# Gathering the key half and the value half of an expert row separately

## The edit

The gather of a tile is split in two: one indirect DMA from `u_tab` into the key half of the buffer, one from `v_tab` into the value half, each of 128 rows of 4 KB. The two tables are now two tensors. A key half is fetched when the dot product of the buffer's earlier tile is done (`dots`), a value half when TensorE has read the earlier one (`rows_used`). GpSimd issues the keys of pair `at` between the values of pair `at - 1`. TensorE waits for the value half through a semaphore of its own.

```diff
+        s_values = [ctx.enter_context(nc.semaphore(f"values{i}")) for i in range(ROWS_2)]
...
                 for jj in range(2):
-                    values = row(PLAN[at][jj][0])[:, D:2 * D]
+                    r, turn, _ = PLAN[at][jj]
+                    values = row(r)[:, D:2 * D]
+                    pe.wait_ge(s_values[r], 16 * (turn + 1))
                     pe.wait_ge(S["weights"], 2 * at + jj + 1)
...
-            def fetch(r, index):
-
-                gp.indirect_dma_start(row(r), None, t["experts"],
-                                      bass.IndirectOffsetOnAxis(ap=index, axis=0)).then_inc(s_row[r], 16)
+            def fetch(half, table, index, done):
+
+                gp.indirect_dma_start(half, None, table, bass.IndirectOffsetOnAxis(ap=index, axis=0)).then_inc(done, 16)
+
+            def number_of(at, jj):
+                b, half, m = place(at)
+                return idxs[:, 2 * m + jj:2 * m + jj + 1] if b is None else eid[:, b % TABLES, 2 * half + jj, m:m + 1]
+
+            def fetch_keys(at, jj):
+                r, _, earlier = PLAN[at][jj]
+                if earlier is not None:
+                    pool.wait_ge(S["dots"], earlier + 1)
+                fetch(row(r)[:, 0:D], t["u_tab"], number_of(at, jj), s_row[r])
+
+            def fetch_values(at, jj):
+                r, _, earlier = PLAN[at][jj]
+                if earlier is not None:
+                    pool.wait_ge(S["rows_used"], earlier + 1)
+                fetch(row(r)[:, D:2 * D], t["v_tab"], number_of(at, jj), s_values[r])
...
                 for jj in range(2):
-                    r, _, earlier = PLAN[at][jj]
-                    if earlier is not None:
-                        pool.wait_ge(S["rows_used"], earlier + 1)
-                    if b is None:
-                        fetch(r, idxs[:, 2 * m + jj:2 * m + jj + 1])
-                    else:
-                        fetch(r, eid[:, b % TABLES, 2 * half + jj, m:m + 1])
+                    fetch_keys(at, jj)
+                    if at > 0:
+                        fetch_values(at - 1, jj)
+            for jj in range(2):
+                fetch_values(NPAIRS - 1, jj)
...
-        "experts": np.concatenate([a["u_tab"][0], a["v_tab"][0]], 1),
+        "u_tab": a["u_tab"][0],
+        "v_tab": a["v_tab"][0],
```

## The program it belongs to

```python
act = jax.nn.gelu(jnp.einsum("tnd,td->tn", u_tab[eid], xb), approximate=False)
return jnp.einsum("tn,tnd->td", g * act, v_tab[eid])
```

## Where the time went without the edit

| what | before |
|---|---|
| time, median of 3 runs (lowest to highest) | 3195.67 us (3193.58 to 3197.49) |
| the profiled execution: its own time / its span | 3199.53 us / 3197.1 us |
| busy share: PE, DVE, ACT, POOL | 73%, 66%, 31%, 37% |
| DMA moved, mean rate over the span | 1240.01 MB, 388 GB/s |
| gathers issued by GpSimd (page, part 5 and the source view of line 1339) | 1032 |
| chain that ended last, by engine | DMA 40%, PE 25%, DVE 15% |

### One profiled run, no edit

The page is one execution under the profiler, slowest core; times in us unless marked ns, Lnnn a source line. Parts: engine busy times, 40 slices in busy tenths (PEclk is TensorE's granted clock), DMA queues, the critical chain, the costliest instruction groups (busy, mean ns, idle before and its releaser), DMA issues.

```text
span 3197.1 us, 29368 instructions
## 1 busy us (share of the span) xinstructions
PE 2347.2 (73%) x8956; PEld 933.2 (29%) x8956; DVE 2112.3 (66%) x5469; ACT 989.4 (31%) x2527; POOL 1181.1 (37%) x1068
## 2 busy tenths in 40 slices
PE   7998577988989557878888788656566665576665
PEld 5776242544555012332334334200000000010000
DVE  1535978797568987578654568995656556455554
ACT  1112233233332334242232433232323233223422
POOL 1001233433433444345343344554444434344432
PEclk9999787989989667988999989866666666576656
DMA  7545998999999999999999999999999999999997
GB/s 292 208 171 199 412 378 345 419 383 375 415 411 402 381 397 420 420 421 420 420 378 418 420 421 419 420 398 422 421 422 421 421 422 421 418 419 422 422 423 297
DMA packets 194125, 1240.01 MB, mean 388 GB/s; under 512 B 23760, under 2 KB 23760, under 8 KB 61872
## 3 DMA queue, kind: packets, MB, share of 16 engines
q0 software_dynamic: 149536, 1083.71, 82.1%
q1 hardware_dynamic: 44432, 154.44, 12.5%
HBM read 1229.02 MB, written 9.04 MB: 387 GB/s over the span
## 4 chain that ended last, share of the span: by engine, by line
DMA 40%; PE 25%; DVE 15%; issue 3%; ACT 2%; POOL 1%; ACTq 0%; POOLq 0%; DVEq 0%
DMA big<-in_experts,eid 31%; PE ps L631 14%; PE ps L969 7%; DMA more_rows<-in_experts,eid 7%; DVE big L1986 4%; PE ps L786 2%; DVE more_rows L1986 2%; DMA w<-in_experts,eid 1%; DVE eid_s L1743 1%; DMA big<-in_experts,idxs 1%; ACT wd L1270 1%; DVE arena L1500 1%; PE ps L825 1%; ACT wd L1272 1%; DVE big L1441 1%
## 5 line engine op out<-in xcount | busy, mean ns | idle before, releaser
L1339 POOL DMA_INDIRECT big<-in_experts,eid x637 | 713.4, 1120 | 1340.3 <-PE ps L969 991.7
L1986 DVE SCALAR_TENSOR_TENSOR big<-big,xr 128x1024 f32<-128x1024 f32 x637 | 770.6, 1223 | 467.1 <-DMA big<-in_experts,eid 455.7
L969 PE MATMUL ps<-big,wd 128*32 128x512 f32 x2548 | 753.8, 788 | 411.5 <-ACT wd L1272 403.9
L1270 ACT ACTIVATE wd<-mask,act 128x32 f32<-128x32 f32 x1024 | 327.8, 320 | 1637.6 <-DVE big L1986 989.8
L631 PE MATMUL ps<-big,wring 128*128 128x384 f32 (+2 forms) x1584 | 545.5, 495 | 15.3 <-DVE arena L1591 7.5
L1339 POOL DMA_INDIRECT more_rows<-in_experts,eid x315 | 370.4, 1176 | 503.4 <-PE ps L969 460.8
L969 PE MATMUL ps<-more_rows,wd 128*32 128x512 f32 x1260 | 376.3, 786 | 201.8 <-ACT wd L1272 200.8
L1986 DVE SCALAR_TENSOR_TENSOR more_rows<-more_rows,xr 128x1024 f32<-128x1024 f32 x315 | 380.9, 1223 | 213.0 <-DMA more_rows<-in_experts,eid 203.6
L631 PEld LDWEIGHTS ps<-big,wring 128*128 128x128 f32 x1584 | 300.1, 195 | 277.8 <-issue 93.2
L969 PEld LDWEIGHTS ps<-big,wd 128*32 128x32 f32 x2548 | 93.8, 121 | 964.7 <-ACT wd L1272 902.8
L1272 ACT ACTIVATE wd<-wd,gate 128x32 f32<-128x32 f32 x1024 | 329.1, 321 | 33.1
(11 more groups left out here) (290 smaller groups left out, 2076.8 us busy)
## 6 DMA issues: line engine op xcount, KB each, us to landing
wring<-in_w_in SPq DMA_DIRECT2D x67, 512.0 KB, 8.5
wring<-in_w_q SPq DMA_DIRECT2D x64, 512.0 KB, 8.3
big<-in_experts,eid POOLq DMA_INDIRECT x637, 18.8
wring<-in_w_ada SPq DMA_DIRECT2D x18, 512.0 KB, 5.0
big<-in_w_ada SPq DMA_DIRECT2D x16, 512.0 KB, 8.0
wring<-in_w_out SPq DMA_DIRECT2D x16, 512.0 KB, 9.2
xr<-in_w_ada SPq DMA_DIRECT2D x14, 512.0 KB, 4.2
wring<-in_w_v SPq DMA_DIRECT2D x11, 512.0 KB, 8.2
```

The lines of the kernel that those rows point to most:

```text
L969: mm = mmul(ps[QUAD * j:QUAD * (j + 1), half, :], wd[:, 2 * (at % 4) + jj, :], values[:, at_h], start=(m == 0), stop=(m == HALF - 1))
L1270: ac(wd[:, c + jj, :], mask[:], ACT.Gelu, scale=act[:, c + jj:c + jj + 1]).then_inc(S["gelu"], 1)
L1339: gp.indirect_dma_start(row(r), None, t["experts"], bass.IndirectOffsetOnAxis(ap=index, axis=0)).then_inc(s_row[r], 16)
L1986: v.scalar_tensor_tensor(out=row(r)[:, 0:D], in0=row(r)[:, 0:D], scalar=1.0, in1=x, op0=ALU.mult, op1=ALU.mult, accum_out=act[:, c:c + 1]) ...
```

## On the chip

The kernel now needs 4.0% more time.

| what | after | before |
|---|---|---|
| time, median | 3324.41 us (3321.33 to 3326.07, 4 runs) | 3196.58 us (4 runs) |
| ratio, 95% interval | 1.040 [1.0387, 1.0413] | |
| the profiled execution: its own time / its span | 3325.01 us / 3323.3 us | 3199.53 us / 3197.1 us |
| busy share: PE, DVE, ACT, POOL | 74%, 64%, 30%, 69% | 73%, 66%, 31%, 37% |
| DMA moved, mean rate | 1240.22 MB, 373 GB/s | 1240.01 MB, 388 GB/s |

The bytes are the same, and the 128 us are new time. Only GpSimd's share has changed much. These are the queues, the chain that ended last by engine, and the gathers' issues with their time to landing, from the page of the kernel after (parts 3, 4 and 6).

The account below looks back on a forecast made before the run. Transfers bound the kernel from 2000 to 3100 us at 417 to 421 GB/s; with second issues GpSimd becomes the limit by 82 + 25 + 35 = 142 us, taken as 125 us, for 3320 us, range 3235 to 3420.

Parts of the forecast that it names:

- The step that an issue costs by its 128 indices and not by its bytes: GpSimd's gather issues: work follows the 128 indices, so half gathers are no cheaper; 0.94 us of work and 0.30 us of issue.
- The forecast's way to a faster kernel: GpSimd's work falls with a gather's bytes and earlier key release lifts 401 GB/s to 420: about 30 us, 3165 us; faster 0.07.
- The sum by stretches: Gather loop by time stretch: two issues at mean duration plus 0.30 us per tile; GpSimd becomes the limit by 142 us.
- The terms of 35 and 25 us: GpSimd's issues: 1200 to 1640 us needs 475 instead of 440 us, 2500 to 3100 us needs 625 instead of 600.
- 385 of 400 us: GpSimd from 800 to 1200 us: two issues per tile need 385 of its 400 us, so the stretch stays as it is.
- The 142 us of the sum: GpSimd's loss, 82 + 25 + 35 us; taken as 125 us, some won back in gaps between the stretched issues.
- The step that 4 KB packets cost something on top: DMA queues: a smaller cost may come on top, as q1 with mostly 4 KB packets moved 386 GB/s, q0 with 8 KB 413.
- the mean of 1.13 us: GpSimd's gathers from 2000 to 2500 us before the change: 204 took 229.93 us of 500, 1.13 us each, read as slack.
- the earlier release of the key halves: Key half fetched once its dot product is done: cannot push a full queue above 421 GB/s, nothing of weight removed.

## Afterwards

### Why the prediction was right

The time came out at 3324.41 us, where 3320 us in a range of 3235 to 3420 was forecast, and for the reason given. That the two agree to 4 us is partly luck, as the sum below shows.

**The main cause: GpSimd cannot issue two gathers per tile as fast as the DMA engines move a tile.** Two issues take 2 x (1.11 + 0.30) = 2.82 us on the mean, and a tile of 1.05 MB needs 2.49 us of DMA at 421 GB/s. From 2000 to 2500 us GpSimd waited about half of the time for a free buffer before the change; after it, it was taken for 495 us of 500 and the gathers landed in 6.4 us in place of 22.5. Three runs show that this is what the time follows. The old kernel, with its single 8 KB gathers and GpSimd given memsets until it had as much to do as in the changed one (2845 us against 2846), took 3315.4 us. The changed kernel with its gathers cut to 62% of the bytes took 3402 us, and the old one with the same cut 2699 us. The change and the memsets differ by 9 us and their intervals overlap; as the memsets spread the load a little otherwise over the loop, those 9 us are not an exact price of all else.

**The step that an issue costs by its 128 indices and not by its bytes** held: the median issue was 938 ns with 8 KB rows and 940 ns with 4 KB rows. The forecast's way to a faster kernel, issues that shrink with the bytes, falls with it.

**The sum by stretches** was right in its largest term and off in the others, which make up for each other. It took, for the tiles of each stretch, two issues at the old mean plus two gaps, and set that against the time that the tiles had taken. Measured is how much later the same tile's gather (after: its value half) starts:

| stretch before the change | tiles | loss forecast | loss measured |
|---|---|---|---|
| 800 to 1200 us | 135 | 0 us | 24 us |
| 1200 to 1640 us | 157 | 35 us | 19 us |
| 1640 to 2000 us | 125 | not in the sum | 3 us |
| 2000 to 2500 us | 203 | 82 us | 76 us |
| 2500 to 3100 us | 231 | 25 us | 13 us |

The terms of 35 and 25 us came in at half; the 24 us of 800 to 1200 us were put at nothing, because 385 of 400 us were needed. In the changed kernel's own 800 to 1200 us GpSimd was taken for 372 us (256 issues of 295.48 us in all, and their gaps) and stood idle for the other 28, waiting for VectorE or TensorE to free a buffer: a need of 96% on the mean is no free 4%. The 142 us of the sum, taken as 125 because some would be won back, stand against 128 us; no row gave that deduction its size.

**The step that 4 KB packets cost something on top** was right in kind; its size stays open. It was read from two queues that moved 386 and 413 GB/s; the full queue of the gathers moves 409 GB/s with 4 KB rows and 421 with 8 KB rows. With VectorE's product replaced in both kernels by a reduction, so that issues are quicker and the queue is full for more of the time, the change costs 42 us, and part of that is still GpSimd, which is taken for 487 of 500 us from 2000 to 2500 us. While GpSimd sets the pace, as in the changed kernel, the two do not add up: the slower engines have time enough, and the change and the memsets, with 4 KB and with 8 KB rows, lie only 9 us apart.

**What the forecast took as given, without asking where it came from,** was the mean of 1.13 us where the shortest issue takes 0.94. That difference makes most of the loss, and it comes from VectorE: an issue that begins while VectorE multiplies two operands from SBUF ends 0.81 us after that product. With the product replaced by a reduction that reads one operand, 1.22 us long as well, the mean issue fell to 0.97 us and the changed kernel took 3228.7 us in place of 3324.4; the old one gained only 9 us by it. So 128 - 42 = 86 us of the loss hang on the product (42 us is what the change costs between the two kernels with the reduction). The reduction also leaves out the write of the product; that this is not the cause, the products with one operand in PSUM, TensorE's result memory, show: beside two-operand operations that read from there 0 of 73 issues were stretched, beside those on SBUF alone 1742 of 1903.

The Trainium skill, SBUF — State Buffer, "SBUF: two separate sides", describes a port pair that GpSimd shares with VectorE as an exclusive lock, taken by a VectorE operation with two SBUF inputs against a GpSimd operation that reads SBUF. The traces agree in the condition on the inputs, by the counts above; that the gather, whose indices lie in SBUF, waits for this port and no other is not shown by any run.

What stays open: the earlier release of the key halves was not tried by itself, and no run shows whether it brought anything; the kernels with cut gathers were timed once.

### What to carry to other kernels

Before a gather is split, its price is counted in issues: issue time plus gap, times the issues, against the time that the DMA engines need for the same bytes; here 2.82 against 2.49 us a tile, from an engine that the page showed 37% busy. A slack of that kind is read per stretch and with the stretched mean, not with the shortest issue. And where gathers come close to that limit, look at what VectorE runs while GpSimd begins an issue: reductions and operations with one of two operands in PSUM left it alone here, those with both in SBUF did not.

### What the runs showed of the hardware

- An indirect gather of 128 rows takes GpSimd, undisturbed, 0.93 to 0.95 us plus 0.30 us to the next, whether the rows have 8 KB, 4 KB or 1 KB. The Trainium skill, DMA: Bandwidth & Descriptors, "Anatomy of one DMA", calls the time of descriptor generation small and variable. The traces do not show that part by itself; here the whole time of a gather on GpSimd set the pace.
- An issue that begins while a VectorE operation with two operands in SBUF runs ends about 0.81 us after it (1742 of 1903 issues took over 1 us); with one of the two in PSUM 0 of 73 did, beside reductions 0 of 805.
- A full queue moved 421 GB/s with rows of 8 KB, 409 GB/s with rows of 4 KB, and about 414 GB/s with rows of 5 KB (the fullest slices, from 2000 to 2500 us, of the old kernel with its gathers cut).
- The DMA busy share stays at 0.98 to 1.03 from 421 down to 378 GB/s, with 4 and with 8 KB rows. The time from issue to landing tells how full the queue is: in 2000 to 2500 us 22.5 us before the change, 6.4 us after it, and 13 us after it with the product replaced by a reduction.
- Cutting bytes made a kernel that is limited by issue slower (3402 against 3324 us): its issues were stretched more where they met VectorE's products, 1.36 against 1.23 us. Why they met them worse is not shown.
